# Mixer output and routing as one stage, ring tiles in dying mixer buffers, one fixed expert instead of two, 37 blocks instead of 38

### What does this kernel compute?

```python
def route(h2, router_w, router_b):
    n = h2.shape[0]
    scores = jax.nn.sigmoid((h2 @ router_w).astype(jnp.float32))
    sel = scores + router_b.astype(jnp.float32)
    grp_score = lax.top_k(sel.reshape(n, N_GROUPS, EXPERTS_PER_GROUP), 2)[0].sum(-1)
    best = jnp.argmax(grp_score, axis=-1)
    in_group = (jnp.arange(N_EXPERTS) // EXPERTS_PER_GROUP)[None, :] == best[:, None]
    _, idx = lax.top_k(jnp.where(in_group, sel, -jnp.inf), TOP_K)
    gate = jnp.take_along_axis(scores, idx, axis=-1)
    return gate / gate.sum(-1, keepdims=True), idx

# moe_ffn: each token's row goes through its TOP_K experts
#   u = silu(xe @ w_gate[e]) * (xe @ w_up[e]);  y = u @ w_down[e]
# and the two results are summed with the gates as weights.

def reference(x, ...):
    for layer in range(DEPTH):
        if layer % 2 == 0:
            mix_out = even_mixer(x, ...)      # two kinds of attention, then concat @ w_out
        else:
            mix_out, v_first = rwkv7_mixer(x, ...)   # ends in (y * g) @ w_out
        h = layer_norm(ALPHA * x + mix_out, ln_g[layer, 0], ln_b[layer, 0])
        ffn = moe_ffn(h, router_w, router_b, moe_w_gate[layer], moe_w_up[layer], moe_w_down[layer])
        x = layer_norm(ALPHA * h + ffn, ln_g[layer, 1], ln_b[layer, 1])
    return x
```

### What does the change do?

`mixer_output` and `moe_route` become one stage, `mixer_route`. The hidden rows of a token tile are turned as soon as its norm is done, and the routing goes in two batches of two token tiles. The ring tiles 1 and 2 of gate and up and the three of down lie in buffers of the mixer or in w_out; in this stage only `down` of position 0 is loaded besides (in the second layer) `gate` and `up` of position 0. FIRST_EXPERTS is 1: position 1 is filled by the order and has one block. In the expert stage the loads of gate run one position ahead of down's. In `rwkv_front` the squares of the keys move to another buffer and out of the loop over "w", and their sums become one run of eight products.

```diff
-FIRST_EXPERTS = 2
-DOUBLE_AT = (0, 1, 4, 10, 16, 22)
+FIRST_EXPERTS = 1
+DOUBLE_AT = (0, 4, 10, 16, 22)
 N_DOUBLE = len(DOUBLE_AT) - FIRST_EXPERTS
 BLOCKS_OF = []
 for _position in range(N_EXPERTS):
     BLOCKS_OF.append([sum(map(len, BLOCKS_OF)) + b for b in range(2 if _position in DOUBLE_AT else 1)])
 N_BLOCKS = sum(map(len, BLOCKS_OF))
+EARLY = len(BLOCKS_OF[0])
 DEEP, X_RING, Y_RING = 3, 4, 3
 LN_EPS = 1e-5
...
+    c["head_ones"] = (np.arange(P + 2 * PAIRS)[None, :] % (2 * PAIRS) == i[:, None] // CHUNK).astype(np.float32)
     c["head_mean"] = (of_head / CHUNK).astype(np.float32)
     c["head_spread"] = np.ascontiguousarray(of_head.transpose(2, 1, 0)).astype(np.float32)
...
             for position in range(FIRST_EXPERTS, N_EXPERTS):
-                load("gate", position, gate_done)
                 load("up", position, up_done)
+                if position + 1 < N_EXPERTS:
+                    load("gate", position + 1, gate_done)
                 load("down", position, down_done)
 
             def repeat(n, j, e):
...
-                    pool.wait_ge(x_transposed, n - X_RING + 1)
-                    pool.wait_ge(slots_copied, n - X_RING + 1)
+                    if n >= X_RING:
+                        pool.wait_ge(x_transposed, n - X_RING + 1)
+                    pool.wait_ge(slots_copied, n - EARLY + 1)
                     pool.sem_inc(gathers_begun, 1)
                     gather_rows(nc, m, layer, n)
 
+            gather_position(1)
             gather_position(2)
             for position in range(N_EXPERTS):
                 if position + 3 < N_EXPERTS:
...
-def mixer_output(nc, m, layer, mixed_T, sources, residual):
+def mixer_route(nc, m, layer, mixed_T, sources, residual):
...
+        hidden_T = mixed_T
...
+        has_slot = pre[:].rearrange("p a (n s) -> p (a n) s", s=2 * P)
...
+        turn_banks, out_banks = [bank(f"psum_turn{i}") for i in range(2)], [bank(f"psum_out{i}") for i in range(2)]
+        bank_logits, bank_rank, bank_lists = bank("psum_logits"), bank("psum_rank"), [bank(f"psum_list{b}") for b in range(2)]
...
+            load_weight(sp, m, layer, "down", 0, 0)
+            hidden = m.h_dram.rearrange("(t p) d -> t p d", p=P)
+            for t in range(NT):
+                sp.wait_ge(dve_finished, t + 1)
+                sp.wait_ge(pool_finished, t + 1)
+                sp.dma_start(hidden[t], m.stream[:, t, :]).then_inc(hidden_stored, 16)
+            sp.wait_ge(hidden_stored, 16 * NT)
...
+            def project(t, halves=(0, 1)):
+                if sources is not None:
+                    pe.wait_ge(copied_act, turn_at["source", t] + 1)
+                    pe.wait_ge(copied_dve, turn_at["source", t] + 1)
+                for half in halves:
+                    if t >= 1:
+                        pe.wait_ge(added, 2 * (t - 1) + half + 1)
...
+            source(0)
+            source(1)
+            project(0)
+            source(2)
+            project(1)
+            turn("hidden", 0)
+            source(3)
+            project(2)
+            pe.wait_ge(router_loaded, 32)
+            turn("hidden", 1)
+            logits(0)
+            project(3, (0,))
+            logits(1)
+            project(3, (1,))
+            pe.wait_ge(chosen_ready, 1)
+            rank(0)
+            rank(1)
+            turn("hidden", 2)
+            logits(2)
+            turn("hidden", 3)
+            logits(3)
+            list_of(0)
+            list_of(1)
+            pe.wait_ge(chosen_ready, 2)
+            rank(2)
+            rank(3)
+            list_of(2)
+            list_of(3).then_inc(list_summed, 1)
+            for j in range(NT):
+                mm = nc.tensor.matmul(psum_order[:, 0:2], chosen_any[:, j, :], m.ones[:, 0:2], start=(j == 0), stop=(j == NT - 1))
+            mm.then_inc(totals_ready, 1)
+            for j in range(NT):
+                mm = nc.tensor.matmul(psum_rank[:, NT, :], m.ones[:], chosen_any[:, j, :], start=(j == 0), stop=(j == NT - 1))
+            mm.then_inc(totals_ready, 1)
+            pe.wait_ge(over_ready, 1)
+            nc.tensor.matmul(psum_order[:, 2:3], m.earlier[0:N_EXPERTS, 0:N_EXPERTS], over[:], start=True, stop=True)
+            nc.tensor.matmul(psum_order[:, 3:4], m.ones[0:N_EXPERTS, 0:N_EXPERTS], over[:], start=True, stop=True).then_inc(over_summed, 1)
+            pe.wait_ge(has_rank_ready, 1)
+            nc.tensor.matmul(psum_order[0:2, 4:4 + N_EXPERTS], m.expert_column[:], has_rank[:], start=True, stop=True).then_inc(order_summed, 1)
...
+            source(0)
+            source(1)
+            source(2)
+            norm(0)
+            copy("hidden", 0)
+            source(3)
+            norm(1)
+            copy("hidden", 1)
+            norm(2)
+            score(0)
+            norm(3)
+            copy("hidden", 2)
+            act.wait_ge(warm_set, 1)
+            nc.scalar.activation(warm[:], warm[:], ACT.Sigmoid)
+            copy("hidden", 3)
+            score(1)
 
         @block.gpsimd
         def _(pool):
...
+            for t in range(3):
+                finish(t)
+            entries(0)
+            finish(3)
+            entries(1)
+            pool.wait_ge(lists_ready, 2)
+            for n in range(EARLY):
+                nc.gpsimd.tensor_copy(m.slot_rows[:, n, :], m.lists[:, n, 0, :]).then_inc(slots_copied, 1)
+            pool.wait_ge(rows_empty, X_RING)
+            pool.wait_ge(hidden_stored, 16 * NT)
+            for n in range(EARLY):
+                pool.wait_ge(slots_copied, n + 1)
+                gather_rows(nc, m, layer, n)
...
+            c.link(nc.vector.memset(group_score[:], -BIG))
+            source(0)
+            source(1)
+            dve.wait_ge(norm_loaded, 48)
+            source(2)
+            add(0)
+            shift(0)
+            finish(0)
+            add(1)
+            copy("hidden", 0)
+            source(3)
+            shift(1)
+            finish(1)
+            pre_free(2)
+            add(2)
+            copy("hidden", 1)
+            shift(2)
+            finish(2)
+            dve.wait_ge(router_loaded, 32)
+            choose(0)
+            pre_free(3)
+            add(3)
+            shift(3)
+            copy("hidden", 2)
+            finish(3)
+            place(0)
+            copy("hidden", 3)
+            choose(1)
+            place(1)
...
-        square = kk_T
+        square = product
...
 
+            pe.wait_ge(consts_loaded, 64)
+            for f in range(KD):
+                pe.wait_ge(square_ready, f + 1)
+                mm = nc.tensor.matmul(psum_norm[:], head_ones[:, 2 * PAIRS - 2 * f:2 * PAIRS - 2 * f + P], square[:, f, :], start=(f == 0), stop=(f == KD - 1))
+            mm.then_inc(norm_summed, 1)
             pe.wait_ge(low_out_loaded, 16 * 5)
             pe.wait_ge(ones_set, 1)
             pe.wait_ge(unit_taken_act, taken[at["g in", 1]])
-            pe.wait_ge(consts_loaded, 64)
             for i in range(2 * NT):
                 bank = take_bank(at["w", i])
                 t, half = i // 2, i % 2
                 nc.tensor.matmul(bank[:], tanh_w[0:LORA_W + 1, t * P:(t + 1) * P], low_out[0:LORA_W + 1, 0, half * 512:(half + 1) * 512],
                                  start=True, stop=True).then_inc(unit_done, 1)
-                pe.wait_ge(square_ready, i + 1)
-                mm = nc.tensor.matmul(psum_norm[heads, :], head_ones[:, i, :], square[:, i, :], start=(i == 0), stop=(i == KD - 1))
-            mm.then_inc(norm_summed, 1)
...
 
+            def key_square(f):
+                act.wait_ge(unit_taken_act, taken[at["k", f]])
+                nc.scalar.activation(square[:, f, :], k_T[:, f, :], ACT.Square, scale=par[:, PARAM["k_k"], f:f + 1]).then_inc(square_ready, 1)
...
                     cast_x(2, 1)
+                    for f in range(4):
+                        key_square(f)
                 if h < 3:
                     cast_w(2 * h + 3)
                 for f in range(4):
                     take("rk"[h // 2], 4 * (h % 2) + f)
                 if h < 2:
                     cast_w(2 * h + 4)
+            for f in range(4, KD):
+                key_square(f)
             cast_w(8)
             act.wait_ge(one_less_set, 1)
             for i in range(2 * NT):
-                nc.scalar.activation(square[:, i, :], k_T[:, i, :], ACT.Square, scale=par[:, PARAM["k_k"], i:i + 1]).then_inc(square_ready, 1)
                 take("w", i)
                 if i == 3:
                     cast_w(9)
             for f in range(KD):
                 take("a", f)
-                if f == 3:
-                    act.wait_ge(norm_summed, 1)
-                    nc.scalar.activation(norm, psum_norm[heads, :], ACT.Sqrt).then_inc(norm_ready, 1)
+            act.wait_ge(norm_summed, 1)
+            nc.scalar.activation(norm, psum_norm[heads, :], ACT.Sqrt).then_inc(norm_ready, 1)
             for f in range(KD):
                 take("decay", f)
...
```

(103 more changed lines are left out.)

339 lines of the change are left out of this document (111 added, 228 removed).

### Where does the old version spend its time?

One profiled execution on the slowest core, in us unless ns is written; L12 is line 12 of the kernel. 1 busy time (PEld: TensorE's weight loads), 2 busy tenths in 40 slices (PEclk: granted clock), 3 DMA queues, 4 the chain that ended last, 5 costly groups with the idle time before them and its releaser, 6 DMA issues. The chain is left out here.

```text
span 2091.2 us, 35164 instructions
## 1 busy us (share of the span) xinstructions
PE 1762.8 (84%) x14548; PEld 1143.6 (55%) x14548; DVE 636.8 (30%) x1256; ACT 383.4 (18%) x660; POOL 311.7 (15%) x368
## 2 busy tenths in 40 slices
PE   7999786999999888429999799979679999989770
PEld 6776535555555554216836699933555555555440
DVE  4418533111111010176415377642401111101014
ACT  3116311000000000033344244420110000000002
POOL 0000011112111111020002232131111112111102
PEclk9999895999999999769959799988779999999995
DMA  7104106799999999442201101123559999999973
GB/s 263 41 10 192 61 0 239 307 386 417 417 417 416 418 417 419 200 142 83 81 20 41 57 21 28 29 90 141 204 213 370 399 417 417 417 417 418 418 294 142
DMA packets 112372, 495.64 MB, mean 237 GB/s; under 512 B 34505, under 2 KB 37065, under 8 KB 61906
## 3 DMA queue, kind: packets, MB, share of 16 engines
q1 hardware_dynamic: 100050, 476.50, 57.1%
q0 software_dynamic: 12160, 16.83, 2.2%
HBM read 485.91 MB, written 30.41 MB: 247 GB/s over the span
## 5 line engine op out<-in xcount | busy, mean ns | idle before, releaser
L558 PE MATMUL psum_gate_e<-w_gate,x_T_e 128*64 128x256 f32 x2432 | 297.0, 402 | 45.9 <-DMA w_gate<-in_moe_w_gate 45.8
L571 PE MATMUL psum_y_e<-w_down,u_T_e 128*64 128x512 f32 x1216 | 275.0, 596 | 29.3 <-issue 29.3
L558 PE MATMUL psum_up_e<-w_up,x_T_e 128*64 128x256 f32 x2432 | 274.8, 379 | 0.0
L558 PEld LDWEIGHTS psum_gate_e<-w_gate,x_T_e 128*64 128x64 f32 x2432 | 178.1, 145 | 145.9 <-DMA w_gate<-in_moe_w_gate 50.4
L558 PEld LDWEIGHTS psum_up_e<-w_up,x_T_e 128*64 128x64 f32 x2432 | 201.6, 137 | 87.3 <-issue 32.5
L510 POOL DMA_INDIRECT y_dram<-y_e,slot_rows x76 | 77.2, 1016 | 800.8 <-DVE y_e L694 785.5
L571 PEld LDWEIGHTS psum_y_e<-w_down,u_T_e 128*64 128x64 f32 x1216 | 92.2, 136 | 167.1 <-issue 165.7
L650 ACT COPY x_T_e<-psum_xT_e 128x512 f32<-128x512 f32 x76 | 44.5, 585 | 661.3 <-PE psum_xT_e L550 661.3
L691 DVE COPY u_T_e<-psum_uT_e 128x256 f32<-128x256 f32 x76 | 32.3, 424 | 382.1 <-PE psum_uT_e L564 382.1
L694 DVE COPY y_e<-psum_y_e 128x512 f32<-128x512 f32 x76 | 52.5, 691 | 268.2 <-PE psum_y_e L571 268.2
L688 DVE TENSOR_TENSOR u_e<-silu_e,psum_up_e 128x256 f32<-128x256 f32 x76 | 32.0, 422 | 260.9 <-PE psum_up_e L558 260.9
(11 more groups left out here) (325 smaller groups left out, 2410.1 us busy)
## 6 DMA issues: line engine op xcount, KB each, us to landing
w_gate<-in_moe_w_gate SPq DMA_DIRECT2D x64, 2048.0 KB, 27.7
w_up<-in_moe_w_up SPq DMA_DIRECT2D x64, 2048.0 KB, 31.0
w_down<-in_moe_w_down SPq DMA_DIRECT2D x64, 2048.0 KB, 25.8
w_rwkv<-in_odd_w_rkv SPq DMA_DIRECT2D x10, 1024.0 KB, 5.1
pair_c<-y_dram SPq DMA_DIRECT2D x8, 1024.0 KB, 7.9
w_gate<-in_even_w_in SPq DMA_DIRECT2D x6, 1024.0 KB, 6.3
w_up<-in_even_w_in SPq DMA_DIRECT2D x6, 1024.0 KB, 10.6
w_out<-in_even_w_out SPq DMA_DIRECT2D x1, 4096.0 KB, 18.4
```

The lines of the kernel that those rows point to most:

```text
L558: mm = nc.tensor.matmul(bank[c * SLOTS:(c + 1) * SLOTS, 0:HALF], x_T[i][:, q, half * SLOTS:(half + 1) * SLOTS], w[:, k, c * HALF:(c + 1) * ...
L571: mm = nc.tensor.matmul(psum_y[i][c * SLOTS:(c + 1) * SLOTS, :], u_T[i][:, q, half * SLOTS:(half + 1) * SLOTS], w[:, k, c * 512:(c + 1) * ...
```

### How long did it take before?

| | us |
|---|---|
| time, median of 3 | 2093.47 (2089.31 to 2094.78) |
| the profiled execution: time, span | 2093.0, 2091.2 |
| TensorE busy | 1762.8 (84% of the span) |
| DVE, ACT, POOL busy | 636.8, 383.4, 311.7 |
| layer 0: last sum with a w_out product; first load by the computed order; last load issued; start of combining | 305.0; 360.5; 829.1; 878.8 |
| layer 1: the same | 1476.5; 1531.8; 1997.3; 2047.5 |
| w_gate, w_up, w_down: loads, KB each, median us to landing | 64 each; 2048; 27.7, 31.0, 25.8 |
| idle of TensorE before L558 (gate products), released by the load of w_gate | 45.8 |

### Did it help?

The kernel now needs 3.1% less time.

| | before | after |
|---|---|---|
| median of 4 runs on one chip | 2094.06 (2089.31 to 2094.78) | 2028.09 (2024.88 to 2030.38) |
| ratio | | 0.969, 95% interval 0.967 to 0.971 |
| profiled execution: time, span | 2093.0, 2091.2 | 2026.8, 2024.9 |

The change makes the kernel 66 us faster; 33 us were forecast. Lines of the page of the kernel after: the span, TensorE's busy time, and in 40 equal slices TensorE's granted clock and the GB/s.

What follows compares the result with a forecast made beforehand. Both expert stages were taken as bound by the weight stream at 415 GB/s. Start and loads give 13 us and 17 us in the two layers, the squares perhaps 3 us: 33 us in all, so 2060 us, range 2040 to 2079.

Steps and rivals of the forecast that it cites:

- The front of the second mixer: In the second mixer's front, taking the squares and their sums out of the interleaving gives perhaps 3 us.
- The start of the stream: Between last projection's sum and first chosen load: 34 us remain, projections wait 11 and 7 us more; stream starts 10 and 14 us earlier.
- Loads and gap: Expert stages: three more loads cost 15 us per layer, the 17 us idle gap goes; with later gaps, about 3 us per layer.
- The way to the other side: Merged stage gives nothing, stream starts 5 us later, loads cost fully, half the gap stays: 22 us slower, 2115 us; slower 0.03.

### Why was the prediction half right?

The direction held, and so did the mechanism given for the joined output and routing stages and for the expert stages. The time, 2060 us with a range of 2040 to 2079, missed the measured 2028 us. Of the 33 us by which the gain was forecast too small (33 for 66), 22 belong to one term of the sum, 5 to a stage that was in no term, and some 6 to the start and length of the weight stream.

- **The front of the second mixer was given 3 us and was worth 25.** This is the step that failed: "The squares and their sums, taken out of the interleaving in the front of the second mixer, give perhaps 3 us." It was one figure for the whole stage, and the clock was not in it. In the kernel before, TensorE waited 2.23 us for ScalarE's first square, and from there its granted clock stood at 0.50 for 42 us, through the `w` products, the narrow sums and the `a` products: a pair of `w` products took 2.06 us for 1.02. After the change it stood at 1.00 throughout, and the stage took 228.6 us for 253.7. 42 us at half rate cost 21 us, the ends of the drop in the stretches beside them (at 0.92 and 0.97) another 1.2 us, and the wait 2.2 us. Put into the kernel before alone, this part took it to 2068.1 us (2095.3 on that chip) and the stage to 228.2 us; the whole change without it took 2052.0 us, inside the stated range. With the squares moved ahead but the sums left at 16 columns the stage took 228.4 us. With the sums widened to 128 columns but left in the loop it took 233.4 us: the clock fell behind the same wait and was back 3 us later. So the clock falls behind the wait: it did in all four profiled kernels that have it and in none of the four without it. It stays down there with narrow sums between the `w` products and came back with wide ones; moving the squares and sums out of the loop ends both. Not shown is why it also stayed down through the `a` products behind the loop, and no run took the wait away with the narrow sums left in the loop. The drop was to be seen in the profile before: its row of granted clock by slices reads 5 in the slice from 1045 to 1098 us, where this loop runs, between slices of 9.
- **What the Trainium skill says of such loops.** The Trainium skill, "TensorE: Matmul & The Clock Gate", section "HAM oscillation — how this bites in real kernels", says that waits (there for a DMA) between short groups of products bring the clock to half rate, and advises to regroup the loop so that products stand together and TensorE stays warm. The run with the squares ahead and the sums at 16 columns agrees: the same products, regrouped, ran at 1.00. The Trainium skill, same page, section "What's actually happening", has half rate for an idle TensorE and full rate once it is busy; here TensorE was counted as busy at half rate for 42 us, and there the measurement decides.
- **The start of the stream.** Forecast: 34 us from the last sum to the first load by the order, 11 us (layer 0) and 7 us (layer 1) for what is put ahead of it, so 10 and 14 us gained. Measured: 34.8 us in both layers, for 55.5 and 55.3 before; the last sum 9.0 and 5.4 us later in its stage; 11.7 and 15.1 us gained. This step was right.
- **Loads and gap.** Forecast: 15 us of loads more per layer against a gap of 17 us (in which the stream of weights ran below its 415 GB/s), counted as even, and some 3 us for later gaps and one block less: 3 us net per layer. Measured: the stage from its first load to combining 6.3 us shorter in layer 0 and 2.5 in layer 1, and 417 GB/s with no gap. With this part alone, the stages left apart, it was 6.6 and 2.7 us. With two fixed experts of two blocks put back into the kernel after, the stages grew by 3.9 and 2.8 us, not by the 12 us of TensorE's work for a block. The mechanism is right; layer 0 was sized 3 us too low, and no run tells apart why it gained more than layer 1. Part of it may be the scatter of single profiles: in the four profiled kernels with the old expert stage, the stage took 516.2 to 520.5 us in layer 0 and 515.4 to 517.4 in layer 1, in the three with the new one 511.6 to 512.1 and 513.1 to 513.3. Together the start and the stage were forecast at 13 and 17 us and measured 18.0 and 17.6.
- **The scan.** It took 195.7 us before and 190.4 after without an edit in it, and was in no term. Over eight profiled kernels with the same scan it took 190.4 to 197.4 us, in joined-stage kernels 190.4, 191.3 and 197.4, in the others 192.5 to 195.7. So 5 of the 66 us go with no part of the change that the runs tell apart; what moves the scan stays open.
- **The way to the other side** (the three loads cost in full, half of the gap stays, the merged stage gives nothing) did not come about: the stream ran without a gap, and the merged stage gave 26.7 us over both layers.

The main cause of the outcome: of 66 us, 26.7 come from the joined output and routing stages, 8.8 from the expert stages, 25.1 from a loop that no longer lets TensorE's clock fall to half rate for 42 us, and 5.3 from the scan without a shown cause.

### What carries over to other kernels?

Read the granted clock of every stage that a diff touches, before sizing a change there: a wait of 2 us was worth 25 us because of what the clock did behind it. A product that needs another engine's result should not be threaded one by one between products that don't; collected into a run of their own, the same products cost their own time only. And when a stream of weights is the limit, count loads and pauses of the stream together: three loads moved behind the routing cost nothing net, since the change also closed a pause of about their length.

### What did the runs show of the hardware that was not expected?

- TensorE's clock can stay at half rate while the profile counts no idle time of TensorE. It stood at 0.50 from 1055.95 to 1097.95 us of the kernel before, and in that through 14 us of `a` products (64 x 128, no narrow ones among them) that run at 1.00 in the kernel after. It fell in the same place in the kernel with the whole change but the front part, and in the one with one fixed expert alone. With wide sums it came back within 3 us of the first slow pair.
- That it stayed down is the exception. In the first expert stage of the kernel before TensorE waited five times for a load of w_gate, for 2.18, 3.48, 3.97, 4.26 and 3.91 us (up to 672.7, 704.6, 785.8, 817.4 and 848.2 us). Each time the clock stood at 0.50 behind the wait and was at 1.00 again 2.5 to 6 us after it, in products of 128 x 64. Waits of 1.47 and 1.67 us there left it at 1.00. The products in which it did not come back are those of 65 x 128 alternating with 128 x 16, and of 64 x 128.
- Single executions of kernels with the old loop are at times much faster: of 19 runs of the kernel before on one chip, three took 2070 to 2075 us and the others 2090 to 2101; of four without the front part, one took 2037 and three 2051 to 2054; of ten with one fixed expert and the stages apart, one took 2062 and the rest 2078 to 2084; of 13 of the kernel before beside that one, one took 2083 and the rest 2092 to 2102. Of the 24 runs with the loop regrouped or the sums widened none stood apart like this (2063 to 2081). Their mean granted clock is higher as well: 0.917 to 0.920 for 0.905 to 0.912; 0.928 for 0.920 to 0.921; 0.923 for 0.911 to 0.917; 0.916 for 0.905 to 0.910. A clock that does not stay down in the old loop would give about these differences, in the time (21 us) and in the mean clock (42 us at 1.00 in place of 0.50 are 0.010 of 2091 us). Where in the kernel it stood higher is not on record, since none of these executions was profiled, so this stays argued.
- The scan differs by up to 7 us between profiled kernels with the same code in it, at mean granted clocks of 0.93 to 0.96 over the stage; the shortest (190.4 us) and the longest (197.4 us) both had 0.93.
